# Turned tokens from the host, fp32 products for convolution and queries, and the w_ada sums moved

### What is the reference?

```python
def rms_norm(x, g):
    xf = x.astype(jnp.float32)
    y = xf * lax.rsqrt(jnp.mean(xf * xf, axis=-1, keepdims=True) + EPS)
    return y.astype(x.dtype) * g

def token_mixer(h_lat, h_ctx, w_in, conv_w, conv_b, cn_g, cn_b, rpb, w_out, with_ctx):
    p_lat = h_lat @ w_in
    q, k, v = [split_heads(t) for t in jnp.split(p_lat[..., 2 * D_CONV:], 3, axis=-1)]
    q_c, k_c, v_c = [split_heads(t) for t in jnp.split(h_ctx @ w_in[:, 2 * D_CONV:], 3, axis=-1)]
    # GLU, depthwise convolution of width 31, LayerNorm, swish
    conv_lat = conformer_conv(p_lat[..., :2 * D_CONV], conv_w, conv_b, cn_g, cn_b)
    # 2-D window attention with a bias, latent queries also read the context keys
    na_lat = neighbourhood_attention(q, k, v, k_c, v_c, rpb)
    y_lat = jnp.concatenate([conv_lat, na_lat], axis=-1) @ w_out
    return y_lat, None

# one layer
mod_lat = jax.nn.silu(c) @ w_ada[layer] + b_ada[layer]
mod_ctx = jax.nn.silu(c_ctx) @ w_ada[layer] + b_ada[layer]
sh1, sc1, gt1, sh2, sc2, gt2 = jnp.split(mod_lat[:, None, :], N_MOD, axis=-1)
csh1, csc1, cgt1, csh2, csc2, cgt2 = jnp.split(mod_ctx, N_MOD, axis=-1)
h_lat = rms_norm(x_lat, g_pre_mix[layer]) * (1.0 + sc1) + sh1
h_ctx = rms_norm(x_ctx, g_pre_mix[layer]) * (1.0 + csc1) + csh1
y_lat, y_ctx = token_mixer(h_lat, h_ctx, w_in[layer], conv_w[layer], ...)
x_lat = x_lat + gt1 * rms_norm(y_lat, g_post_mix[layer])
h_lat = rms_norm(x_lat, g_pre_ffn[layer]) * (1.0 + sc2) + sh2
# PEER: queries, top 16 of 128 x 128 experts per head, gather of their u and v rows
f_lat = peer_ffn(h_lat, peer_wq[layer], peer_keys[layer], peer_u[layer], peer_v[layer])
x_lat = x_lat + gt2 * rms_norm(f_lat, g_post_ffn[layer])
```

### What was edited?

The host now lays the tokens out with channels on partitions, in two halves of 416, rolled so that the 158 tokens of the convolution come first; the turns on TensorE are gone. The sums of squares are made by products with a matrix of ones. The convolution and query tiles are multiplied in float32 from raw weights in up to six buffers, without splits, and ahead of keys and values, which stay in three bf16 products. Of the high parts of the second half, four are copied by ScalarE. Seven `add_mod` lie among the taps, one after the first pair's softmax, two in each of the next three pairs, one behind, and one after the first gate rows; loads of weights, bias and `w_ada` are put in a new order. The diff, cut to its core:

```diff
-OWN0 = GRID_W
...
-SPAN0 = OWN0 - PAD
+SPAN0 = 0
+OWN0 = PAD
+FIRST = KEYS // 2
...
-        groups = [(0, 3 * P), (3 * P, KEYS - 3 * P)]
-        turns = [(g, k) for g in range(2) for k in range(KD)]
+        groups = [(0, 0, SPAN), (0, SPAN, FIRST), (1, 0, KEYS - FIRST)]
+        turns = [(g, k) for g in range(3) for k in range(KD)]
+        HI_ON_ACT = [KD + k for k in range(1, KD, 2)]
+        def tokens(n):
+            g, k = turns[n]
+            which, a, b = groups[g]
+            return x_t[which][:, k, a:b]
...
-        tiles += [("k", c) for c in range(CA - 1)] + [("v", 0), ("k", CA - 1)]
-        tiles += [("v", i) for i in range(1, KD // 2)] + [("q", c) for c in range(CA)]
-        ringed = [t for t in tiles if t[0] != "v"]
+        tiles += [("q", c) for c in range(CA)]
+        PLAIN = len(tiles)
+        tiles += [("k", c) for c in range(CA - 1)] + [("v", c) for c in range(KD // 2 - 1)]
+        tiles += [("k", CA - 1), ("v", KD // 2 - 1)]
+        ringed = [t for t in tiles[PLAIN:] if t[0] != "v"]
         KEY_HALF = KEYS // 2
-        pieces = [(kind, c, SPAN0, SPAN) for kind, c in tiles[:NCONV]]
-        pieces += [("k", c, h * KEY_HALF, KEY_HALF) for c in range(CA) for h in range(2)]
-        for t in range(CA):
-            pieces += [("v", t, 0, D_NA), ("q", t, OWN0, OWN)]
-        pieces += [("v", t, 0, D_NA) for t in range(CA, TT)]
-        SCORED_AFTER = CA
+        pieces = [(kind, c, SPAN0, SPAN) for kind, c in tiles[:NCONV]] + [("q", c, OWN0, OWN) for c in range(CA)]
+        K_ORDER = [(0, 0), (1, 0), (2, 0), (0, 1), (1, 1), (3, 0), (2, 1), (3, 1)]
+        pieces += [("k", c, h * KEY_HALF, KEY_HALF) for c, h in K_ORDER]
+        pieces += [("v", t, 0, D_NA) for t in range(TT)]
...
-        TURNS_AFTER = {1: (8, 9), 2: (10, 11), 3: (12, 13), 4: (14, 15)}
-        LO_AT_TAP = {3: 10, 5: 11, 7: 12, 10: 13, 12: 14, 14: 15, 17: 16, 20: 17, 26: 18}
-        TAKE_AT = {0: (3,), 1: (4,), 2: (5,), 3: (6,), 4: (7,), 5: (8,), 6: (9,), 7: (10,), 8: (11,), 10: (12,), 11: (13,),
-                   12: (14, 15), 13: (16,), 14: (17,), 16: (18,), 18: (19,)}
-        MODS_BEFORE_CENTRED = 2
+        MODULATE_AT = {1: (8, 9, 10), 2: (11, 12, 13), 3: (14, 15), 8: (16, 17), 9: (18, 19), 10: (20, 21), 11: (22, 23)}
+        COPY_LATER_AT, ROOT_LATER_AT = 6, 7
+        LO_AT_TAP = {1: 15, 3: 16, 5: 17, 6: 18, 9: 19}
+        TAKE_AT = {10: (12,), 11: (13,), 12: (14,), 14: (15, 16, 17), 16: (18,), 17: (19,)}
+        MOD_AT_TAP = {7: 0, 10: 1, 13: 2, 16: 3, 20: 4, 24: 5, 28: 6}
         NADA = 2 * KD
-        EARLY = KD + 1
+        EARLY = len(MOD_AT_TAP)
+        MOD_IN_PAIR = 2
+        LATE = EARLY + 1 + MOD_IN_PAIR * (PAIRS - 1) + 1
         MODB = 8
...
+            for i in range(4):
+                load_tokens(i)
             for k in range(KD):
                 sp.dma_start(ada_first[k], io["w_ada"][k * P:(k + 1) * P, 0:2 * D]).then_inc(ada_first_in[k], 16)
...
+            for k in range(KD):
+                pe.wait_ge(squared, k + 1)
+                nc.tensor.matmul(bank(TOTAL_BANK)[:, 0:FIRST], ones[:], temp[:, k % TEMPS, 0:FIRST], start=(k == 0),
+                                 stop=(k == KD - 1)).then_inc(total_mm, 1)
...
+            def later_groups():
+                pe.wait_ge(later_squared, KD)
+                for r in range(2):
+                    for j in range(4):
+                        last = nc.tensor.matmul(bank(TOTAL_BANK)[32 * j:32 * j + 32, 0:FIRST], ones[:, 0:32],
+                                                later_sq[:, 4 * r + j, :], start=(r == 0), stop=(r == 1))
+                last.then_inc(later_mm, 1)
+            def later_total():
+                pe.wait_ge(later_out, 1)
+                nc.tensor.matmul(bank(TOTAL_BANK)[:, 0:FIRST], mean_w[:], rstd_rows[1], start=True,
+                                 stop=True).then_inc(later_mm, 1)
...
+            def project_plain(tile_range):
+                for i in tile_range:
+                    wait_tile(pe, i)
+                    if last_in_bank(i) is not None:
+                        wait_read(pe, last_in_bank(i))
+                for k in range(KD):
+                    if 0 in tile_range:
+                        pe.wait_ge(modulated, k + 1)
+                    for i in tile_range:
+                        c0, width = pieces[i][2:]
+                        last = nc.tensor.matmul(bank(bank_of[i])[:, 0:width], raw_of(i)[:, k * P:(k + 1) * P],
+                                                x_t[0][:, k, c0:c0 + width], start=(k == 0), stop=(k == KD - 1))
+                        if k == KD - 1:
+                            last.then_inc(piece_mm, 1)
+            project_plain(range(2))
+            for i in range(2, PLAIN):
+                project_plain(range(i, i + 1))
+                if i == COPY_LATER_AT - 1:
+                    later_groups()
+                if i == ROOT_LATER_AT - 1:
+                    later_total()
+            for n in range(PLAIN, PLAIN + 2 * CA):
+                i = tiles.index(pieces[n][:2])
                 wait_split(pe, i)
-                project(i, 1, i, SPAN)
-                for n in TURNS_AFTER.get(i, ()):
-                    turn(n)
-            pe.wait_ge(h_lo, len(turns))
-            for c in range(CA):
-                i = tiles.index(("k", c))
-                wait_split(pe, i)
-                project(number[("k", c, 0)], 2, i, KEY_HALF)
+                pe.wait_ge(h_lo, (1 if pieces[n][2] == 0 else 2) * KD)
+                project(n, 1, i, KEY_HALF)
...
-            wait_split(pe, tiles.index(("v", KD // 2 - 1)))
+            wait_split(pe, len(tiles) - 1)
             for t in range(CA):
                 project_v(t)
-                i = tiles.index(("q", t))
-                wait_split(pe, i)
-                project(number[("q", t, OWN0)], 1, i, OWN)
-                if t == 1:
-                    pe.wait_ge(conv_done, CC)
-                    mean_of(conv, 0, mean_mm)
-                if t == 3:
-                    pe.wait_ge(sq_done, 1)
-                    mean_of(conv_sq, OWN, var_mm)
...
             scores(0)
+            pe.wait_ge(conv_done, CC)
+            mean_of(conv, 0, mean_mm)
             project_v(CA + 1)
+            pe.wait_ge(sq_done, 1)
+            mean_of(conv_sq, OWN, var_mm)
...
+            for k in range(KD):
+                act.wait_ge(x_in[k // 2], 16)
+                if k >= TEMPS:
+                    act.wait_ge(total_mm, k - TEMPS + 1)
+                nc.scalar.activation(temp[:, k % TEMPS, 0:FIRST], x_t[0][:, k, :], ACT.Square).then_inc(squared, 1)
+            act.wait_ge(total_mm, KD)
+            nc.scalar.activation(rstd_rows[0], bank(TOTAL_BANK)[:, 0:FIRST], ACT.Sqrt, bias=eps[:, 0:1],
+                                 scale=1.0 / D).then_inc(std_done, 1)
...
             def modulate(n):
                 g, k = turns[n]
-                c0, width = groups[g]
-                act.wait_ge(tr_mm, n + 1)
-                if n >= TEMPS:
-                    act.wait_ge(h_lo, n - TEMPS + 1)
-                spans = [(0, 0, width)] if g == 0 else [(0, 0, LAT - c0), (1, LAT - c0, width)]
+                act.wait_ge(xn_done, KD if g < 2 else KD + k + 1)
+                width = tokens(n).shape[-1]
+                spans = [(0, 0, width)] if g < 2 else [(0, 0, LAT - FIRST), (1, LAT - FIRST, width)]
                 for which, a, b in spans:
-                    last = nc.scalar.activation(temp[:, n % TEMPS, a:b], bank(TR_BANKS[n % 3])[:, a:b], ACT.Identity,
+                    last = nc.scalar.activation(tokens(n)[:, a:b], tokens(n)[:, a:b], ACT.Identity,
                                                 bias=mod1[:, which, k:k + 1], scale=gs1[:, which, k:k + 1])
                 last.then_inc(modulated, 1)
-            take(0)
+                if g == 2 and KD + k in HI_ON_ACT:
+                    act.wait_ge(modulated, n + 1)
+                    nc.scalar.copy(hp[:, k, 0, FIRST:KEYS], tokens(n)).then_inc(h_hi_act, 1)
+            def copy_later():
+                act.wait_ge(later_mm, 1)
+                nc.scalar.copy(rstd_rows[1], bank(TOTAL_BANK)[:, 0:FIRST]).then_inc(later_out, 1)
+            def root_later():
+                act.wait_ge(later_mm, 2)
+                nc.scalar.activation(rstd_rows[1], bank(TOTAL_BANK)[:, 0:FIRST], ACT.Sqrt, bias=eps[:, 0:1],
+                                     scale=float(D_CONV) / (32 * D)).then_inc(std_done, 1)
...
                 v.wait_ge(std_done, g + 1)
-                c.then_wait(v, nc.vector.reciprocal(rstd[:, t0:t1], std[:, t0:t1]))
-                for t in range(t0, t1):
-                    r = KEY_ROWS[t]
-                    nc.vector.tensor_scalar(x_sb[0:r, t, :], x_sb[0:r, t, :], rstd[0:r, t:t + 1], None,
-                                            ALU.mult).then_inc(xn_done, 1)
+                c.then_wait(v, nc.vector.reciprocal(rstd_rows[g], rstd_rows[g]))
+                for k in range(KD):
```

(142 more changed lines are left out.)

115 lines of the change are left out of this document (44 added, 71 removed).

### What does the profiler show before the change?

One profiled execution on the slowest core, in us unless ns is written; L12 is line 12 of the kernel. 1 busy time (PEld: TensorE's weight loads), 2 busy tenths in 40 slices (PEclk: granted clock), 3 DMA queues, 4 the chain that ended last, 5 costly groups with the idle time before them and its releaser, 6 DMA issues.

```text
span 636.4 us, 5902 instructions; the slowest of 8 cores (630.1 to 636.4 us)
## 1 busy us (share of the span) xinstructions
PE 469.4 (74%) x1844; PEld 233.1 (37%) x1844; DVE 373.4 (59%) x991; ACT 168.7 (27%) x397; POOL 125.4 (20%) x139
## 2 busy tenths in 40 slices
PE   2468899997997567686777688588767756767655
PEld 0038655654554543242333334234322222222222
DVE  0059899986887865555545655555555553444342
ACT  1168442225413211311311311221221131111112
POOL 2000000000000332323323232323232232222200
PEclk9997999999999978889889898979898898898987
DMA  8994978496969899999999999999999999999980
GB/s 235 340 309 118 313 265 267 145 299 229 343 213 316 289 315 336 339 341 342 326 331 342 342 338 344 330 332 339 341 346 343 328 334 324 334 346 340 342 306 34
DMA packets 30433, 192.46 MB, mean 302 GB/s; under 512 B 3329, under 2 KB 3585, under 8 KB 9793
## 3 DMA queue, kind: packets, MB, share of 16 engines
q0 software_dynamic: 18432, 134.23, 62.2%
q1 hardware_dynamic: 11970, 57.86, 27.8%
HBM read 191.55 MB, written 0.52 MB: 302 GB/s over the span
## 4 chain that ended last, share of the span: by engine, by line
DMA 57%; DVE 17%; PE 15%; issue 6%; ACT 2%; SPq 2%; POOL 0%; DVEq 0%
DMA ada_reg<-in_peer_uv,idx 24%; DMA wide_reg<-in_peer_uv,idx 19%; PE ps L776 9%; DMA macc<-in_peer_uv,idx 7%; DMA wide_reg<-in_w_in_t 5%; DVE conv_reg L1124 5%; DVE macc L1110 4%; PE ps L576 2%; DMA ada_reg<-in_w_ada 2%; DVE wide_reg L1051 2%; DVE wide_reg L1073 1%; PE ps L663 1%; SPq L468 1%; SPq L476 1%; DVE slab_reg L1051 1%
## 5 line engine op out<-in xcount | busy, mean ns | idle before, releaser
L1424 DVE CUSTOM_DVE_ANT_0 wide_reg<-wide_reg,ps 128x1024 f32<-128x1024 f32 x63 | 76.9, 1221 | 95.6 <-DMA wide_reg<-in_peer_uv,idx 95.6
L1027 POOL DMA_INDIRECT ada_reg<-in_peer_uv,idx x52 | 49.0, 943 | 323.1 <-DVE idx L1364 211.5
L1424 DVE CUSTOM_DVE_ANT_0 wide_reg<-ada_reg,ps 128x1024 f32<-128x1024 f32 x52 | 63.5, 1221 | 74.4 <-DMA ada_reg<-in_peer_uv,idx 74.4
L776 PE MATMUL ps<-wide_reg 128*128 128x512 f32 x132 | 66.3, 645 | 27.4 <-ACT wide_reg L972 27.4
L776 PE MATMUL ps<-ada_reg,conv_reg 128*128 128x512 f32 x112 | 64.0, 727 | 27.8 <-ACT conv_reg L972 27.8
L1027 POOL DMA_INDIRECT wide_reg<-in_peer_uv,idx x63 | 59.3, 942 | 113.2 <-PE ps L776 111.9
L776 PE MATMUL ps<-wide_reg,conv_reg 128*128 128x512 f32 x120 | 61.5, 658 | 17.8 <-ACT conv_reg L972 17.8
L776 PE MATMUL ps<-ada_reg,wide_reg 128*128 128x512 f32 x96 | 49.4, 662 | 21.1 <-ACT wide_reg L972 21.1
L576 PE MATMUL ps<-wide_reg 128*128 128x158 bf16 (+2 forms) x480 | 56.8, 281 | 5.8 <-DVE wide_reg L1073 4.2
L776 PEld LDWEIGHTS ps<-wide_reg 128*128 128x128 f32 x132 | 26.7, 210 | 67.8 <-ACT wide_reg L972 37.3
L978 ACT ACTIVATE conv_reg<-conv_reg 128x2 f32<-128x2 f32 x64 | 13.0, 203 | 143.5 <-DVE conv_reg L1424 143.5
(11 more groups left out here) (186 smaller groups left out, 547.1 us busy)
## 6 DMA issues: line engine op xcount, KB each, us to landing
ada_reg<-in_w_ada SPq DMA_DIRECT2D x20, 1024.0 KB, 8.8
wide_reg<-in_w_in_t SPq DMA_DIRECT2D x20, 512.0 KB, 6.8
wide_reg<-in_w_out SPq DMA_DIRECT2D x4, 1024.0 KB, 14.3
qkv_reg<-in_wq_t SPq DMA_DIRECT2D x4, 1024.0 KB, 26.4
slab_reg<-in_xs SPq DMA_DIRECT2D x6, 512.0 KB, 22.4
qkv_reg<-in_w_ada SPq DMA_DIRECT2D x3, 1024.0 KB, 22.0
slab_reg<-in_wq_t SPq DMA_DIRECT2D x3, 1024.0 KB, 16.9
slab_reg<-in_bias SPq DMA_DIRECT2D x5, 288.0 KB, 8.2
```

The lines of the kernel that those rows point to most:

```text
L776: last = nc.tensor.matmul(bank(F_BANKS + h), diag[n % DIAGS], uv_buf[n % PAIR_BUFS][:, D + h * HALF:D + (h + 1) * HALF], start=(n == 0), s ...
L1027: pool.indirect_dma_start(uv_buf[n % PAIR_BUFS], None, io["peer_uv"], bass.IndirectOffsetOnAxis(ap=idx[:, n:n + 1], axis=0)).then_inc(uv_i ...
L1424: nc.vector.tensor_tensor_reduce(prod, uv_buf[n % PAIR_BUFS][:, 0:D], banks(Y_BANKS), 1.0, 0.0, ALU.mult, ALU.add, dots[:, n:n + 1]).then_ ...
```

### How long did it take before?

| | |
|---|---|
| median of 3 runs | 638.84 us |
| profiled execution, its time | 638.19 us |
| its span, slowest core (fastest 630.1) | 636.4 us |
| TensorE busy | 469.4 us, 74% |
| VectorE busy | 373.4 us, 59% |
| ScalarE busy | 168.7 us, 27% |
| chain that ended last: by DMA | 57% |
| chain: by VectorE, by TensorE | 17%, 15% |
| moved from and to memory | 192 MB, mean 302 GB/s |

### Faster or slower?

Slower: a run takes 2.7% more time than it did.

The changed kernel took 655.79 us (median of 4 runs, 654.01 to 658.9) against 638.81 us before: a ratio of 1.027, with a 95% interval of 1.025 to 1.030. It is 17 us slower.

A forecast was written before the change was run, and what follows sets the result against it. Gathers on nearly full DMA engines bound the kernel from 216.42 us, mostly VectorE ahead of them. -3.5 + 6 + 4 = 6.5 us earlier, about 5 us kept at the end, gave 633.5 us, range 624 to 642 us.

The forecast's parts named there:

- 3.5 us lost ahead of the convolution: Front of the kernel: VectorE's token work delays the convolution's first tap from 75.52 to 79 us, 3.5 us lost.
- 6 us won by splits that leave the taps: Behind the first tap on VectorE: five weight splits of 1.2 us leave the taps and what follows, 6 us won.
- that the sums would fill idle time: VectorE, taps to last sum: w_ada sums keep 2.4 us each but fill idle time, of which 4 us go.
- VectorE was idle 13 us between the taps and the last sum: Kernel before: about 13 us of VectorE idle there, 4 us of them ahead of the attention.
- The rival way to a loss: Token work and late root delay keys and values, scores about 10 us later, 650 us; no chance of its own given.
- The first tap at 79 us: Start of the convolution on VectorE: first tap at 79 us against 75.52 us before.
- The cost of a float32 tile: Convolution products on TensorE: a 158-column tile of eight products costs about 2.7 us; eight tiles end near 63 us.
- the start of the products: Front, TensorE: the convolution's products begin at 41 us, about 8 us ahead of the old 49.33 us.
- the gain at the gathers reaches the end: Gathers, from 216.42 us on: the change is worth what it moves their start; about 5 of 6.5 us kept.

### Why was the prediction wrong?

The prediction was 633.5 us with a range of 624 to 642; the kernel took 655.8 us. Its sum was 3.5 us lost ahead of the convolution, 6 us won by splits that leave the taps, and 4 us won by sums over `w_ada` that fill VectorE's idle time.

**The step that failed most: that the sums would fill idle time.** The main cause of the slowdown is that the attention, from the turn of the first head's probabilities to the turn of the last, takes 35.4 us instead of 22.9. (A turn is TensorE's product with the identity that brings the keys of one head's probabilities onto the partitions; there are eight.) Of these 12.5 us about 9 are the moved sums over `w_ada` (two behind the softmax of each of three pairs of heads), and about 3 the norm of the convolution (below). The stretch is a loop of TensorE and VectorE: VectorE's idle microseconds in it are waits for TensorE, and TensorE waits for VectorE's next copy in turn. Two sums of 2.35 us ahead of such a copy don't fill a gap, they lengthen the round: TensorE's wait there went from 0.88 to 4.24 us. The eight turns, as medians of each core's own times (so two columns add up to the totals within 0.3 us); the clock is the one granted from 110 to 140 us:

| kernel | clock | first to third turn | third to eighth turn |
|---|---|---|---|
| before | 1.00 | 4.3 us | 18.6 us |
| before, only the sums moved | 1.00 | 4.3 us | 31.3 us |
| changed | 1.00 | 7.5 us | 27.6 us |
| changed, sums put back | 1.00 | 8.1 us | 19.1 us |
| changed | 0.81 | 7.6 us | 27.9 us |
| changed, at most one sum in a pair of heads | 0.81 | 7.5 us | 21.0 us |
| changed, root and swish left out | 0.81 | 5.0 us | 29.8 us |
| changed, both of these | 0.81 | 5.0 us | 21.0 us |

The second column of times follows the sums, and the first follows the norm of the convolution. With all sums put back to their old places, the changed kernel's turns are short again, but it took 9.6 us more (668.8 against 659.2 us on that chip): the mean of the convolution now stands behind the first score product on TensorE, VectorE waits 11.76 us for it on core 3 and makes seven sums only after that. In whole times: with only the sums moved the old kernel took 650.2 us instead of 639.1. Its third to eighth turn is longer than that of the changed kernel in part because VectorE also waits 3.6 us there for loads of `w_ada`, against 1.1 us. With at most one sum in a pair, at the clock of 0.81, the changed kernel took 3.9 us less (669.0 against 672.9 us), and with root and swish left out in both, 9.3 us less (664.5 against 673.8 us).

The places that the sums left had been free. Behind the attention three of them had run beside the output projection, whose 7.13 us hid them. Core 3 before:

```profile
184.75 7.13 PE L696 MATMUL ps<-wide_reg,conv_reg 128*128 128x512 f32 x16
...
185.98 7.12 DVE L1110 SCALAR_TENSOR_TENSOR macc<-ada_reg,silu_c,macc 128x2048 f32<-128x2048 f32 x3
```

The idle time was misread as well. VectorE was idle 13 us between the taps and the last sum, as the prediction said, but 10 us of them lay in the attention, inside the loop. Ahead of it were 3 us, not 4, and nearly all of them were waits of the sums for their own loads, which moving sums doesn't fill. Core 3 before:

```profile
137.92 2.35 DVE L1110 SCALAR_TENSOR_TENSOR macc<-ada_reg,silu_c,macc 128x2048 f32<-128x2048 f32 x1 [1.17 <-DMA ada_reg<-in_w_ada]
...
141.76 2.35 DVE L1110 SCALAR_TENSOR_TENSOR macc<-ada_reg,silu_c,macc 128x2048 f32<-128x2048 f32 x1 [1.49 <-DMA ada_reg<-in_w_ada]
```

The rival way to a loss that the prediction named, keys and values so late that TensorE reaches the scores 10 us later and the kernel takes 650 us, is not what happened at a clock of 1.00: TensorE began the scores 1.8 us later and VectorE read them 1.1 us later. Where the clock was 0.81 TensorE began them at 155.9 us, 16.7 us later than before.

**The first tap at 79 us: mis-sized, 88 us.** The cost of a float32 tile was right (16 instructions in 2.41 us, 2.7 forecast), and so was the start of the products (42 us, 41 forecast). But the convolution began 12.5 us later than before instead of 3.5. ScalarE had not been priced: it modulates the second half in two spans per row and copies half of the high parts itself, and VectorE stood 5.08 us for its first high part of key weights. Timeline of the changed kernel, core 7:

```profile
66.96 2.75 DVE L1104 RECIPROCAL conv_reg<-conv_reg 128x416 f32<-128x416 f32 x1
...
78.92 1.22 DVE L1118 TENSOR_TENSOR wide_reg<-wide_reg 128x1024 bf16<-128x1024 f32 x1 [5.08 <-ACT wide_reg L878]
...
80.20 29.97 PE L622 MATMUL ps<-wide_reg 128*128 128x416 bf16 x155 [8.20 <-DVE wide_reg L1118]
```

Ahead of it VectorE, in order, waited 3.67 us for the last value tile before it could split on. By the first scores the delay had shrunk to 1.1 us: from the first tap to the first scores the changed kernel takes 11.5 us less, where the prediction's 6 us for splits and 4 us for sums make 10. But 4.7 us of it are two sums and 1.6 us the norm's two steps on VectorE that now stand behind the first scores, so they were moved and not saved. The delay did cost: with the convolution and query products cut to one bf16 product (the low halves left out), the taps came 8.3 us earlier, the first scores 8.2 us, and the kernel took 9.3 us less (649.9 against 659.2 us), still 11.0 us over the kernel before. As an estimate from this, about 9 of the 22.3 us by which the prediction missed are this term.

**What the sum had left out: the norm of the convolution between the first two pairs.** It brings ScalarE three table loads of 1.28 us between exponentials that had none (one before the root, one before the swish, one back), and the swish itself. TensorE's second turn waits 2.43 us on core 7 for a copy that ScalarE makes behind them. From the first turn to the third it takes 7.5 us instead of 4.3. With root and swish computed as the identity they took 5.0 us, and the kernel with thinned sums took 4.3 us less (668.8 to 664.5 us). With two sums in a pair nothing was gained (673.8 us, against 672.9 us on another chip of the same clock), since the sums then waited for their loads instead. The norm also puts two mean products of 1.16 and 1.05 us on TensorE ahead of the first turn, which comes 17.4 us behind the first score product instead of 15.2. Root and swish have no part in that: it is 19.8 us at a clock of 0.81 with and without them. No run took the mean products out. The Trainium skill, page "ScalarE: Activation LUTs", section "What ACT_TABLE_LOAD costs", gives 1283 ns for the load, as the traces show. That section adds a drain of about 1380 ns to every switch, which these rows don't show apart: the next exponential starts 0.02 us behind the load.

**That the gain at the gathers reaches the end:** right as a mechanism, with the other sign. The gathers start 16.8 us later by the median core and the kernel is 17.0 us slower.

**What is left open.** The 16.8 us are 1.8 us until TensorE begins the scores, 2.2 us from there to the first turn, 12.5 us of turns and 0.3 us behind them. Within the turns, it wasn't separated how much is the sums' own time and how much the clock that falls behind longer waits (0.74 from 160 to 180 us, 1.00 before). Late loads have a share that depends on the variant: in the changed kernel VectorE waits 1.1 us for them in the loop by the median (0 to 2.1 by core), with only the sums moved 3.6 us, with root and swish left out 3.3 us. That thinning the sums is worth 9.3 us without root and swish and only 3.9 us with them isn't fully explained.

### What carries over to other kernels?

Idle time of an engine inside a loop of two engines is not room: look at what ends each wait. If it ends with the filler's own load, filler can't fill it. Put filler work only behind the instruction for which the other engine waits, or where a long piece of the other engine hides it, as the output projection hid the three last sums. Before work is moved out of a place, ask whether it was free there. Where a change lightens one engine, price the others that feed its next step, down to the order in which each of them works through its queue, and count table switches when a norm is moved between exponentials.

### What did the runs show of the hardware?

One program is granted different clocks in different places (1.00 is 2.4 GHz, 0.50 is 1.2 GHz). The changed kernel was granted 1.00 in the products of keys and values in two sets of runs and 0.81 in a third, and variants of it were granted 0.81 in a fourth, from 52 us to past 200 us but for the dips to 0.50 behind long waits. The change took 14 to 17 us more at 0.81; the kernel before took 638.8 to 639.1 us in all four sets. The grant fell to 0.81 a few microseconds after the float32 products had come to full clock, and in the kernel before, whose products at that place are bf16 and are broken by turns, it did not fall. On the chip of the second set (659.2 us), where keys and values had 1.00, the changed kernel too was granted 0.81 for 9 to 15 us from 51 to 53 us on, within the float32 products, on all eight cores; with these products cut to one bf16 pass on the same chip there was no 0.81 ahead of 80 us. In the first set (655.8 us) there was none at that place with the float32 products either. So the float32 products, or how densely they fill TensorE, have a part in it, and the chip or its state has another; the two weren't separated. 0.81 is neither of the two levels, 1.2 and 2.4 GHz. The Trainium skill, page "TensorE: Matmul & The Clock Gate", section "Seeing it yourself", describes a peak-current limiter that holds a die at 13/16 of its clock, 1.95 GHz, which is 0.81; the number agrees. That section has 1.95 GHz as the clock to budget for sustained dense products on all cores on the default power profile; the stretch from 90 to 140 us at 1.00 with TensorE busy throughout differs from it, and here the measurement decides.

A granted clock of 1.00 at the start of a trace can be empty. The windows of the profile show a granted clock of 1.00 from 20 to 40 us for the kernel before and 0.55 for the changed one (core 3). But TensorE's products of the first loads of `w_ada`, 128x512 and the same in both kernels, took 1.94 us before, as in the changed kernel where its clock is 0.50, and not 1.06 us, as in the changed kernel where it is 1.00. The kernel before on core 3:

```profile
25.26 1.94 PE L543 MATMUL ps<-qkv_reg,silu_c 128*32 128x512 f32 x8 [2.66 <-DMA qkv_reg<-in_w_ada]
```

The changed kernel on core 3, at 1.00 and at 0.50:

```profile
20.60 1.06 PE L590 MATMUL ps<-ada_reg,silu_c 128*32 128x512 f32 x8 [1.97 <-DMA ada_reg<-in_w_ada]
...
27.58 1.94 PE L590 MATMUL ps<-qkv_reg,silu_c 128*32 128x512 f32 x8 [2.18 <-DMA qkv_reg<-in_w_ada]
```

The trace of the kernel before holds no record of the clock ahead of 42 to 46 us, by core. So the kernel before did these products at half clock from the start, the changed one from 22 us on, and the half clock at the front is no cost of the change.
